# Attention: the rounding and low part of the query's rope one tile step later, GpSimd's rope sum behind the normalising of the step's tile

## The edit

In `act_step` and `dve_step`, rounding and rope low of a query unit are done two steps behind the unit instead of one; within the step they keep their place (ahead of the exponent on ScalarE, behind the low part of the turned tile on VectorE). In `pool_step` the tile of the step is normalised first, and the sum, still one step behind the unit, comes after it and waits until that tile is normalised. Nothing else is changed.

```diff
@@ act_step
         if n < HEADS * HEAD_TILES:
-            if n > 0 and self.beside(n - 1):
-                self.rope_act(act, self.beside(n - 1))
+            if n > 1 and self.beside(n - 2):
+                self.rope_act(act, self.beside(n - 2))
             self.exponent(act, n)
@@ dve_step
         if n < HEADS * HEAD_TILES:
-            if n > 0 and self.beside(n - 1):
-                self.rope_dve(dve, self.beside(n - 1))
+            if n > 1 and self.beside(n - 2):
+                self.rope_dve(dve, self.beside(n - 2))
             if s == 3 and h > 0 and h % 2 == 0:
@@ pool_step
     def pool_step(self, pool, n):
+        self.normalise(pool, n)
         if n > 0 and self.beside(n - 1):
-            pool.wait_ge(self.S["norm_done"], 2 * n)
+            pool.wait_ge(self.S["norm_done"], 2 * n + 2)
             self.rope_pool(pool, self.beside(n - 1))
-        self.normalise(pool, n)
```

## The program it belongs to

```
q = (rmsnorm(c_q) @ w_uq).reshape(b, s, 8, 64 + 32)
q_nope, q_rope = q[..., :64], q[..., 64:]
q_rope = concat([x1 * cos - x2 * sin, x2 * cos + x1 * sin])     # x1, x2: halves of q_rope
sc = (einsum(q_nope, k_nope) + einsum(q_rope, k_rope)) * (64 + 32) ** -0.5
p  = softmax(where(causal, sc, -inf));   o = p @ v;   out = o @ w_o_mla
```

## Baseline

| | |
|---|---|
| median of 3 runs | 2233.1 us (2231.65 to 2235.87) |
| the profiled execution | 2231.14 us |
| its span, first to last instruction | 2229.3 us |
| granted TensorE clock, mean | 0.992 of 2.4 GHz |
| PE busy | 2145.4 us (96%) |
| DVE busy | 1367.7 us (61%) |
| ACT busy | 979.3 us (44%) |
| POOL busy | 405.3 us (18%) |

### Its profile

One profiled execution on the slowest core, in us unless ns is written; L12 is line 12 of the kernel. 1 busy time (PEld: TensorE's weight loads), 2 busy tenths in 40 slices (PEclk: granted clock), 3 DMA queues, 4 the chain that ended last, 5 costly groups with the idle time before them and its releaser, 6 DMA issues.

```text
span 2229.3 us, 25934 instructions
## 1 busy us (share of the span) xinstructions
PE 2145.4 (96%) x9837; PEld 1780.6 (80%) x9837; DVE 1367.7 (61%) x1719; ACT 979.3 (44%) x1559; POOL 405.3 (18%) x444
## 2 busy tenths in 40 slices
PE   5999999999999999999999888899899999999998
PEld 4888788878887888888888677788788888888886
DVE  7667865557587656211212788677856766557666
ACT  6443333334364776311323666545533333333444
POOL 3123320000032221000011455402213331000012
PEclk9999999999999999999999999999999999999999
DMA  3355442253442111222410100265335453216234
GB/s 123 95 171 186 159 166 71 68 196 102 153 161 84 52 52 50 76 67 66 134 43 25 29 10 10 104 218 194 108 103 190 165 193 119 71 51 228 94 137 156
DMA packets 220293, 249.85 MB, mean 112 GB/s; under 512 B 24261, under 2 KB 161546, under 8 KB 220170
## 3 DMA queue, kind: packets, MB, share of 16 engines
q1 hardware_dynamic: 220170, 248.19, 34.0%
HBM read 192.06 MB, written 55.57 MB: 111 GB/s over the span
## 4 chain that ended last, share of the span: by engine, by line
PE 86%; DVE 6%; ACT 3%; issue 2%; POOL 2%; DMA 0%; SPq 0%; POOLq 0%; ACTq 0%; DVEq 0%
PE ps L88 28%; PE ps L90 28%; PE ps L89 28%; PE ps L2322 1%; PE ps L2290 1%; ACT a_probs L2266 1%; POOL a_rot L2207 1%; DVE a_pt L98 1%; PE ps L361 0%; DVE a_s L2256 0%; DVE w_lo L98 0%; DVE entry_y L346 0%; DVE exit_x L1337 0%; DMA entry_x<-in_x_dram 0%; DVE ff_w_lo L98 0%
## 5 line engine op out<-in xcount | busy, mean ns | idle before, releaser
L98 DVE TENSOR_TENSOR ff_w_lo<-ff_raw,ff_w_hi 128x512 fp32r<-128x512 f32 x264 | 214.0, 814 | 171.8 <-ACT ff_w_hi L94 171.5
L88 PE MATMUL ps<-ff_t,ff_w_hi 128*128 128x512 f32 x704 | 274.1, 389 | 0.4 <-DVE ff_w_lo L98 0.2
L90 PE MATMUL ps<-ff_t,ff_w_lo 128*128 128x512 f32 x704 | 273.9, 389 | 0.0
L89 PE MATMUL ps<-ff_t,ff_w_hi 128*128 128x512 f32 x704 | 273.9, 389 | 0.0
L94 ACT ACTIVATE ff_w_hi<-ff_raw 128x512 fp32r<-128x512 f32 x264 | 164.9, 627 | 179.5 <-PE ps L90 173.0
L88 PE MATMUL ps<-d_b_hi,d_a_hi 128*128 128x512 f32 x608 | 237.5, 391 | 3.8 <-DVE d_a_lo L98 3.7
L90 PE MATMUL ps<-d_b_hi,d_a_lo 128*128 128x512 f32 x608 | 236.6, 389 | 0.0
L89 PE MATMUL ps<-d_b_lo,d_a_hi 128*128 128x512 f32 x608 | 236.6, 389 | 0.0
L98 DVE TENSOR_TENSOR w_lo<-w_raw,w_hi 128x1024 fp32r<-128x1024 f32 (+2 forms) x81 | 90.5, 1119 | 233.2 <-ACT w_hi L94 233.2
L88 PE MATMUL ps<-ff_b,ff_w_hi 128*128 128x512 f32 x528 | 208.0, 394 | 6.0 <-ACT ff_u2x L696 5.0
L89 PE MATMUL ps<-ff_b,ff_w_hi 128*128 128x512 f32 x528 | 206.8, 392 | 0.0
(11 more groups left out here) (301 smaller groups left out, 4297.6 us busy)
## 6 DMA issues: line engine op xcount, KB each, us to landing
ff_raw<-in_ffn_w_gate_dram SPq DMA_DIRECT2D x44, 512.0 KB, 3.9
ff_raw<-in_ffn_w_up_dram SPq DMA_DIRECT2D x44, 512.0 KB, 4.0
d_sums<-in_ffn_w_down_dram SPq DMA_DIRECT2D x44, 512.0 KB, 4.1
sums_scratch<-d_sums SPq DMA_DIRECT2D x88, 256.0 KB, 2.6
w_raw<-in_w_in_dram SPq DMA_DIRECT2D x32, 512.0 KB, 4.0
d_raw<-sums_scratch SPq DMA_DIRECT2D x24, 512.0 KB, 3.3
w_raw<-in_w_out_dram SPq DMA_DIRECT2D x24, 512.0 KB, 4.2
spill_scratch<-ff_st SPq DMA_DIRECT2D x44, 256.0 KB, 2.9
```

The source lines that it names most:

```text
L88: pe.matmul(out, lh, rh, start=start, stop=False, skip_group_check=go_on)
L89: pe.matmul(out, lh, rl, start=False, stop=False, skip_group_check=go_on)
L90: return pe.matmul(out, ll, rh, start=False, stop=stop, skip_group_check=go_on)
L98: return nc.vector.tensor_tensor(lo, src, as_f32(hi), ALU.subtract)
```

## Measured

Slower: a run takes 0.59% more time than it did.

The changed kernel takes 2245.76 us (median of 4 runs, 2245.12 to 2247.44) against 2232.38 us before: ratio 1.0059, 95% interval 1.0042 to 1.0077, 13.4 us slower. The forecast was 6.9 us slower, 2240.0, with a range of 2234 to 2248. The profiled execution took 2246.14 us, with a span of 2244.3 us and a mean clock of 0.988 (before 2231.14, 2229.3 and 0.992). DVE, ACT and POOL are busy as long as before (1366.3, 979.2, 405.7 us); PE is busy 2153.1 us, 7.7 more, with the same 9837 matmuls.

What follows compares the result with a forecast made beforehand. TensorE, busy nearly throughout the attention, was taken as the bound. 3 x 2.0 + 1.0 + 2 x 0.4 - 0.5 - 0.4 = +6.9 us gave 2240.0 us against the runs' median of 2233.1; range 2234 to 2248.

Steps and rivals of the forecast that it cites:

- rival 3: TensorE falls to half clock after the new waits in each odd head: 4.3 us more, 2244 us; chance 20%.
- The chain: Exponent, reciprocal, scaling, sum, rounding run before the next exponent: 4.5 us at odd heads' fifth tile, 4.2 at even heads' third.
- The q unit's bank: In odd heads TensorE's next q unit waits for VectorE's k_lo, which uses the same bank: 1.5 us later.
- Odd heads: Heads 1, 3, 5, units at the fourth tile: turn(31) waits for VectorE's delayed work, +2.0 us per head.
- rival 2: Same order of events, but slack takes most of the delay: about +2.6 us, 2236 us; chance 17%.
- Even heads: Heads 2, 4, 6, unit at the second tile: rope low delays a turn, +1.0 us in head 4, +0.4 in others.
- First and last head: Head 0's exponent at tile 2 and head 7's low part of tile 55 are freed: -0.5 and -0.4 us.
- The eighth-tile units: At a head's first tile, delay lies under TensorE's work in odd heads, is given back in even ones: no cost.
- VectorE and GpSimd blocking each other: By the skill's rule, even heads' scaling before the moved sum takes up to 0.5 us longer, 1.5 in all; not counted.
- What would show it: Profile signs: ScalarE's sum wait not falling, exponents 4.5 us apart, q unit wait about 1.5, period about 54 us.
- Rival 1: ScalarE's wait for the sum goes and nothing replaces it: 6 us of TensorE waits go, 2227 us; chance 7%.

Runs made afterwards that it cites:

- the filled kernel: The changed kernel with idle matmuls, results thrown away, put into TensorE's waits of the even heads: 2237.95 us, ratio 1.0028 to the kernel before.

## Review

### Why the prediction was right, and where it was not

The direction and the range held. The size did not: +13.4 us is nearly twice the +6.9, and 2245.76 us is nearer to rival 3's 2244 than to the forecast's 2240. The range held because it had room for the clock, which the sum leaves out. By its steps:

- **The chain.** Forecast 4.5 us between the exponents of an odd head's fifth and sixth tile and 4.2 us at an even head's third: measured 4.45 (1328.93 to 1333.38) and 4.20 (in head 4). Right.
- **The q unit's bank**, forecast 1.5 us late: the wait is 1.27. **Odd heads**, forecast +2.0: +1.68, +1.70 and +1.46. Right, sizes a little high, and by the same 0.3 us all along: counted from the head's 1.80 wait, exp(28), freed of the sum, came 0.43 us earlier and not 0.15, and everything behind it was late by that much less (exp(30) +2.0 for +2.3, q unit +1.2 for +1.5). Nothing was regained on the way, so rival 2 is out.
- **Even heads**, forecast +0.4, +1.0, +0.4 for heads 2, 4 and 6: +2.66, +3.22 and +3.75. This is the term that was mis-sized. At full clock, in the filled kernel, they take 25.69, 25.68 and 25.91 us, +0.50, +1.15 and +0.49 against the kernel before, so its order was right too; what the sum lacks is the clock. The assumption in it that heads 2 and 6 had paid for their half clock already was wrong in kind: the changed kernel has longer stretches of it there, and new ones in head 4.
- **Rival 3, the clock**, given 20% and 4.3 us, placed "in each odd head". It happened as well as the forecast and cost about 7 us, some 6 more than in the kernel before, and not in the odd heads where TensorE's new wait lies but in the even heads behind them. (The prediction gives the wait of head 6 as 1.48 us; the trace has 1.69 there.) The Trainium skill ("TensorE: Matmul & The Clock Gate", What's actually happening) says that the rate follows how busy the engine has been; the filled runs agree, with 1.00 in place of 0.91 to 0.94.
- **First and last head**, forecast -0.5 and -0.4: -0.2 and -0.35. In head 0 the 1.50 wait of the earlier trace rows didn't go, it came back as 1.30 ahead of the scores of tile 5.
- **The eighth-tile units**, forecast free under TensorE's work: not quite. Inside the whole change TensorE waits 1.27 instead of 1.01 us for the turn of the odd heads' fourth tile (heads 1 and 3), and these heads are 0.2 and 0.3 us longer than with the fourth-tile units changed alone. Changed alone they cost 5.7 us, with 0.6 in the odd heads 1 and 3 and most of the rest where the clock was lower; how much of it the clock is was not measured apart.
- **VectorE and GpSimd blocking each other.** (6.9 and 1.5 are +8.4, not the prediction's +8.5.) The scaling in front of the moved sum at tile 34 took 0.73 us beside VectorE's weight low part, 0.06 more than before, so the 1.5 us that the rule would have added in that place did not come. It did come elsewhere: the reciprocal of tile 35, 0.55 us when nothing stands beside it, took 0.92 in the kernel before and takes 1.43 now, since pair_lo, with two SBUF inputs, starts 0.20 us ahead of it instead of 0.71. GpSimd's timeline of the kernel before:

```profile
1349.41 0.92 POOL L2272 TENSOR_TENSOR a_s<-a_s,expo 128x1 f32<-128x1 f32 x1 [2.14 <-ACT a_probs L2266]
```

GpSimd's and VectorE's of the changed kernel:

```profile
1353.13 0.73 POOL L2275 TENSOR_SCALAR a_probs<-a_probs,a_s 128x384 f32<-128x384 f32 x1
...
1356.85 1.43 POOL L2272 TENSOR_TENSOR a_s<-a_s,expo 128x1 f32<-128x1 f32 x1 [1.64 <-ACT a_probs L2266]
...
1352.84 0.56 DVE L98 TENSOR_TENSOR w_lo<-w_raw,w_hi 128x384 fp32r<-128x384 f32 x1 [0.83 <-ACT w_hi L94]
...
1356.65 1.23 DVE L98 TENSOR_TENSOR a_v<-a_o,a_v 128x1024 fp32r<-128x1024 f32 x1
```

That reciprocal and the scaling behind it ended level with VectorE's low part of tile 34 (both let turn(35) go at 1359.2), so it cost next to nothing. The rows also say why the scaling at 1353.13 was spared. The reciprocal is longer by 0.37 us with 0.52 of pair_lo left to run (before), and by 0.88 with 1.03 left (after): by what is left, less 0.15. The scalings of 384 columns are longer by 0.48 with 0.69 of the weight low part left (at 1318.85, before), and by 0.06 with 0.27 left (at 1353.13): by what is left, less 0.21. What counts is how much of the VectorE instruction is left when the GpSimd one begins.

- **What would show it**: the period was to be about 54 us; it is 53.6 at full clock and 55.7 to 56.9 as run. That ScalarE's wait for the sum would not fall was wrong: it fell by half, since it is only 0.4 to 0.6 us each for the eighth-tile units, and none for the second-tile units of heads 2, 4 and 6. The time was lost behind that wait, not in it.

Rival 1, the only one that ended faster, is out by the 4.45 us.

### What to carry to other kernels

Moving a consumer one step back frees nothing if its producer moves back as well: add up the chain from one step's exponent to the next and compare it with the distance that the two have today. Look at every queue that the waiting instruction stands in; here two engines held the same tile, and freeing one brought nothing. And where TensorE is the bound with 1 to 2 us waits, price a longer wait as itself plus the half clock that may follow, and test that share with idle matmuls in the waits before the order of events is blamed.

### What the runs showed of the hardware

In heads 1 to 6 TensorE never waited for more than 2 us at a time, and still fell to half clock. Each such stretch began in a wait or up to 1.7 us behind one (at 1297.4 us, in the 1.48 wait that ends at 1297.47, in the kernel before; at 1345.5, behind the 1.90 wait that ends at 1344.32, in the changed kernel) and then lasted 3.5 to 7 us, through work and further waits. Three to seven idle matmuls per wait kept the clock at 1.00 in nine of nine periods of three kernels.

What a wait costs can't be read from the wait alone. The 1.48 us in head 2 of the kernel before had half clock behind them, the 1.48 us in head 4 had none, and the 1.80 us at the start of every odd head had none in any run that has them. With rounding and rope low three steps behind, the wait at the end of the odd head was 1.91 instead of 1.55 us and the clock of the next head fell from 0.93 or 1.00 to 0.82; the same 1.9 us with them two steps behind at the fourth-tile units alone came with 0.87, 0.87 and 0.93.

A GpSimd instruction that began beside a VectorE instruction with two SBUF inputs was held for what that one had left to run, less 0.15 us (reciprocal) or 0.21 us (scaling); with 0.21 us left, as for the scaling at 1295.18 in the kernel before (0.67 us), it lost nothing.
